# State-space output stage of a hybrid layer: scaling by the reciprocal root on TensorE, norm weight in the PSUM copy

## The edit

VectorE no longer scales y. It writes two sets of diagonal tiles, `rsdD[0]` with `rsd` rounded to bf16 and `rsdD[1]` with the remainder, for all chunks at once. TensorE multiplies each 128x128 block of y by both, accumulating in PSUM, which transposes and scales. A PSUM tile now holds one feature block j for 512 tokens; the copy out multiplies by the norm weight, which is one value for each partition there (`snwT`). VectorE copies the even j, ScalarE the odd. In part 1 the turn of the second token tile is interleaved with the projection of the first. `norm_squares(2, 0)`, `norm_sums(2, 0)`, `norm_rstd(2, 0)` and `norm_scale(2, 0)` move to later places in their engines' programs. The norm weight is loaded as 8 rows and turned with the other columns, where it was broadcast over all partitions before.

```diff
 TensorE
             def ssd_out(M):
                 w = M.w
-                for c in range(M.NCK):
-                    for g in range(2):
-                        bt = begin("yt%d" % g, w, c).bitcast(BF16)
-                        e.wait_ge(*at("yn", w, c, g))
-                        for j in range(4):
-                            ins = e.transpose(bt[:, j * 128:(j + 1) * 128], M.T_yn[g][:, j * 128:(j + 1) * 128], identB)
-                        ins.then_inc(*inc("f_yt%d" % g, w, c))
-                e.wait_ge(*at("yT0", w, M.NCK - 1))
-                e.wait_ge(*at("yT1", w, M.NCK - 1))
-                outproj_ssd(M, [M.yT[:, j, :] for j in range(8)])
+                def turned(tl, j):
+                    bk = begin("yt" + "ab"[j % 2], w, tl, j)
+                    for cc in range(4):
+                        c = tl * 4 + cc
+                        yj = M.yz[j // 4][:, c, (j % 4) * 128:(j % 4 + 1) * 128]
+                        ins = acc(bk[:, cc * 128:(cc + 1) * 128], [(yj, M.rsdD[0][:, c, :]), (yj, M.rsdD[1][:, c, :])])
+                    ins.then_inc(*inc("f_yt", w, tl, j))
+
+                e.wait_ge(*at("rsdD", w))
+                for j in range(8):
+                    turned(0, j)
+                for tl in range(M.NTL):
+                    e.wait_ge(*at("yT0", w, tl, 6))
+                    e.wait_ge(*at("yT1", w, tl, 7))
+                    for m in range(8):
...
+                        outproj_tile(M, 4, m, tl, 8, 512, [M.yT[:, j, :] for j in range(8)])
+                        if tl + 1 < M.NTL:
+                            turned(tl + 1, m)
+                        if w == 1 and (tl, m) in ((0, 5), (1, 0)):
+                            norm_sums(2, tl, sq8)
...
                 for g in range(2):
                     ssd(M, g)
-                if M.w == 1:
-                    norm_sums(2, 0, sq8)
                 ssd_out(M)
 ScalarE
                 for g in range(2):
                     ssd(M, g)
-                if w == 1:
-                    norm_squares(2, 0)
...
                 e.activation(M.rsd, M.sst, AF.Exp, scale=-0.5).then_inc(*inc("rsd", w))
+                for tl in range(M.NTL):
+                    for j in range(1, 8, 2):
+                        e.wait_ge(*at("f_yt", w, tl, j))
+                        e.activation(M.yT[:, j, tl * 512:(tl + 1) * 512], banks.of("yt" + "ab"[j % 2], w, tl, j), AF.Copy,
+                                     scale=snwT[:, j:j + 1]).then_inc(*inc("yT1", w, tl, j))
+                    if w == 1 and tl == 0:
+                        norm_squares(2, 0, sq8)
                 if w == 1:
                     norm_rstd(2, 0)
-                for c in range(M.NCK):
-                    e.wait_ge(*at("f_yt1", w, c))
-                    e.copy(M.yT[:, 4:8, c * 128:(c + 1) * 128], ...)
             norm_apply(2, 0)
             norm_mod(2, 1)
 VectorE
                 e.wait_ge(*at("rsd", w))
-                for c in range(NCK):
-                    for g in range(2):
-                        if c > 0:
-                            e.wait_ge(*at("f_yt%d" % g, w, c - 1))
-                        e.scalar_tensor_tensor(M.T_yn[g], M.yz[g][:, c, :], M.rsd[:, c:c + 1],
-                                               snw_bc[:, g * 512:(g + 1) * 512], ALU.mult, ALU.mult).then_inc(*inc("yn", w, c, g))
-                        if g == 0:
-                            e.wait_ge(*at("f_yt0", w, c))
-                            e.tensor_copy(M.yT[:, 0:4, c * 128:(c + 1) * 128], ...).then_inc(*inc("yT0", w, c))
-                if w == 1:
-                    norm_scale(2, 0)
-                outproj_ssd(M)
+                e.tensor_copy(M.rsdh, M.rsd).then_inc(*inc("rsdh", w))
+                e.wait_ge(*at("rsdh", w))
+                ident = identB.unsqueeze(1).to_broadcast([128, NCK, 128])
+                e.tensor_tensor(M.rsdl, M.rsd, M.rsdh, ALU.subtract).then_inc(*inc("rsdl", w))
+                e.tensor_tensor(M.rsdD[0], ident, M.rsdh.unsqueeze(2).to_broadcast([128, NCK, 128]), ALU.mult)
+                e.wait_ge(*at("rsdl", w))
+                e.tensor_tensor(M.rsdD[1], ident, M.rsdl.unsqueeze(2).to_broadcast([128, NCK, 128]), ALU.mult) \
+                    .then_inc(*inc("rsdD", w))
+
+                def even_tile(tl, j):
+                    e.wait_ge(*at("f_yt", w, tl, j))
+                    e.tensor_scalar(M.yT[:, j, tl * 512:(tl + 1) * 512], banks.of("yt" + "ab"[j % 2], w, tl, j), snwT[:, j:j + 1], None,
+                                    ALU.mult).then_inc(*inc("yT0", w, tl, j))
+
+                for j in range(0, 8, 2):
+                    even_tile(0, j)
+                for tl in range(M.NTL):
+                    for m in range(8):
+                        residual((1, w, 4, m, tl), 1, m, M.v, M.T0, tl)
+                        if tl + 1 < M.NTL and m % 2 == 0:
+                            even_tile(tl + 1, m)
+                        if w == 1 and (tl, m) == (0, 7):
+                            norm_scale(2, 0)
+                        if w == 1 and (tl, m) == (1, 0):
+                            norm_scale(2, 1)
```

More of the change, by code:

```diff
@@ L175, in program @@
             "rec": "Srec", "str": "Sst", "bb": "eL", "yin": "yadd", "byf": "t1", "byb": "t2",
-            "bz": "zs", "yt0": "yT0", "yt1": "yT1", "yo0": "yst0", "yo1": "yst1"})
+            "bz": "zs", "yta": "yT0", "ytb": "yT1", "yo0": "yst0", "yo1": "yst1"})
         A = Room(sb, 0, SB_BYTES)
@@ L206, in program @@
         ARENA = SB_BYTES - arena0
-        BC_BYTES = 9 * 512
+        BC_BYTES = 512
         FA = Room(sb, arena0, ARENA - BC_BYTES)
-        bcT = view(sb, arena0 + ARENA - BC_BYTES, 1124, F32)
-        rowtab = hT[:, 6:8, :].bitcast(F32).rearrange("p k t -> p (k t)")[:, 0:1360]
+        bcT = view(sb, arena0 + ARENA - BC_BYTES, 108, F32)
+        rowtab = hT[:, 6:8, :].bitcast(F32).rearrange("p k t -> p (k t)")[:, 0:336]
         wa2 = cst[:, 128:384].bitcast(BF16)
@@ L247, in program @@
         negm = [cstb[:, (9 + d) * 128:(10 + d) * 128].unsqueeze(1).to_broadcast([128, 4, 128]) for d in range(2)]
[L248 to L254, removed]
+        dsk_bc = bcT[:, 0:16]
+        dtb_bc = bcT[:, 16:48]
+        a_bc = bcT[:, 48:80]
+        dskF = bcT[:, 80:88]
+        dskH = bcT[:, 88:92].bitcast(BF16)
+        dskL = bcT[:, 92:100]
+        snwT = bcT[:, 100:108]
         REF = 64
@@ L329, in __init__ @@
                 self.T_junk = MA.take(512, BF16)
-                if is2d:
-                    self.ssacc = MA.take(2 * NCK, F32, 256)
                 assert MA.off <= o_oT
@@ L345, in __init__ @@
                 self.T_xw = [[MM.take(512, BF16) for _ in range(2)] for _ in seqs]
-                if not is2d:
-                    self.ssacc = MM.take(2 * NCK, F32, 256)
                 MA.off = o_set[0]
@@ L355, in __init__ @@
                 self.T_t2 = spare.take(512, F32)
+                self.ssacc = (MA if is2d else MM).take(2 * NCK, F32, 256)
                 self.dskD = spare.take(2 * 4 * 128, BF16).rearrange("p (n j f) -> p n j f", n=2, j=4)
-                MA.off = o_set[0]
+                MA.off = o_set[1]
                 self.yT = MA.take(8 * NT, BF16).rearrange("p (j t) -> p j t", j=8)
[L359 to L362, removed]
+                MA.off = o_front
+                self.rsdD = [MA.take(NCK * 128, BF16).rearrange("p (c f) -> p c f", f=128) for _ in range(2)]
+                MM.off = MM_ph
+                self.sst = MM.take(NCK, F32, 256)
+                self.rsd = MM.take(NCK, F32, 256)
+                self.rsdh = MM.take(NCK, BF16, 256)
+                self.rsdl = MM.take(NCK, F32, 256)
                 if is2d:
@@ L570, in outproj_gla @@
                         outproj_tile(M, 0, m, tl, 8, 512, [M.oT[:, j, :] for j in range(8)])
[L572 to L579, removed]
             def mixer_front(M):
@@ L811, in ssd_out @@
                 w = M.w
-                for c in range(M.NCK):
-                    for g in range(2):
-                        bt = begin("yt%d" % g, w, c).bitcast(BF16)
-                        e.wait_ge(*at("yn", w, c, g))
-                        for j in range(4):
-                            ins = e.transpose(bt[:, j * 128:(j + 1) * 128], M.T_yn[g][:, j * 128:(j + 1) * 128], identB)
-                        ins.then_inc(*inc("f_yt%d" % g, w, c))
-                e.wait_ge(*at("yT0", w, M.NCK - 1))
-                e.wait_ge(*at("yT1", w, M.NCK - 1))
-                outproj_ssd(M, [M.yT[:, j, :] for j in range(8)])
-            e.wait_ge(*at("consts", 2))
+                def turned(tl, j):
[12 more added lines that the diff above has]
+                    for m in range(8):
+                        if tl == 0 and m % 4 == 0:
+                            e.wait_ge(*slots.landed(("wo", w, 4, m // 4)))
+                        outproj_tile(M, 4, m, tl, 8, 512, [M.yT[:, j, :] for j in range(8)])
[3 more added lines that the diff above has]
+                            norm_sums(2, tl, sq8)
```

(33 more changed lines are left out.)

## What the kernel has to compute

```python
def _rmsnorm(x, w):
    y = x * lax.rsqrt(jnp.mean(x * x, axis=-1, keepdims=True) + EPS)
    return y * w

y = y_f + flip(y_b) + xs * d_skip[:, None]
y = _rmsnorm(y.reshape(b, l, SSD_INNER) * silu(z), ssd_norm_w)     # SSD_INNER = 1024
out = jnp.concatenate([o, y], axis=-1) @ w_out
x = x + g2 * out
h = _rmsnorm(x, norm_ffn2) * (1 + sc3) + sh3                       # feeds the second SwiGLU
```

## The kernel as it stood

| what | value |
|---|---|
| time before, median of 3 executions | 1632.48 us (1631.94 to 1634.25) |
| the profiled execution's own time; its span | 1634.05 us; 1632.5 us |
| TensorE busy (matmul) | 1404.7 us, 86% of the span |
| VectorE, ScalarE, GpSimd busy | 41%, 40%, 13% |
| TensorE's share of the chain that ended last | 69% |
| mean of one VectorE tensor_tensor, 128x512 (L1409) | 708 ns |
| mean of one VectorE residual from PSUM, 128x512 (L1162) | 751 ns |
| mean of one ScalarE 128x512 out of PSUM (L916) | 597 ns |

### One profiled run, no edit

One profiled execution on the slowest core, in us unless ns is written; L12 is line 12 of the kernel. 1 busy time (PEld: TensorE's weight loads), 2 busy tenths in 40 slices (PEclk: granted clock), 3 DMA queues, 4 the chain that ended last, 5 costly groups with the idle time before them and its releaser, 6 DMA issues.

```text
span 1632.5 us, 25424 instructions; the slowest of 8 cores (1619.4 to 1632.5 us)
## 1 busy us (share of the span) xinstructions
PE 1404.7 (86%) x8637; PEld 732.1 (45%) x8774; DVE 672.1 (41%) x1328; ACT 647.8 (40%) x1460; POOL 205.4 (13%) x202
## 2 busy tenths in 40 slices
PE   4689999999977878588888996798649999999996
PEld 4344444444434454444444455445424444444444
DVE  2411112111466464746665428715866222221124
ACT  2811111101656365526776146636646211111035
POOL 1110111110212221111111103004000000000000
PEclk9799999999989998889999999899969999999998
DMA  9939767785567951353333522010403343334503
GB/s 235 147 37 119 102 92 92 86 106 54 54 79 100 127 85 27 50 65 46 46 47 53 65 39 40 2 26 1 53 1 51 41 55 50 45 34 49 53 3 152
DMA packets 186692, 106.60 MB, mean 65 GB/s; under 512 B 77622, under 2 KB 183367, under 8 KB 186568
## 3 DMA queue, kind: packets, MB, share of 16 engines
q0 software_dynamic: 172320, 85.24, 42.8%
q1 hardware_dynamic: 14248, 19.73, 3.7%
HBM read 179.70 MB, written 10.49 MB: 116 GB/s over the span
## 4 chain that ended last, share of the span: by engine, by line
PE 69%; DVE 10%; issue 7%; ACT 6%; DMA 5%; SPq 1%; DVEq 0%; POOL 0%; ACTq 0%; POOLq 0%
PE PS L490 63%; DVE SB L1370 2%; DMA SB<-ffn_w_in 2%; DMA SB<-xin 2%; ACT SB L1024 2%; DVE SB L1381 2%; DVE SB L1409 1%; DMA SB<-w_mod 1%; PE PS L769 1%; PE PS L506 1%; PE PS L817 1%; DVE SB L1427 1%; ACT SB L890 1%; ACT SB L958 1%; SPq L1631 1%
## 5 line engine op out<-in xcount | busy, mean ns | idle before, releaser
L490 PE MATMUL PS<-SB 128*128 128x512 bf16 (+4 forms) x5832 | 1141.4, 352 | 57.6 <-DVE SB L1285 8.6
L490 PEld LDWEIGHTS PS<-SB 128*128 128x128 bf16 x5948 | 526.7, 99 | 647.4 <-issue 100.0
L1169 DVE TENSOR_TENSOR SB<-SB,PS 128x512 bf16<-128x512 f32 x132 | 90.5, 688 | 371.0 <-PE PS L490 362.5
L916 ACT ACTIVATE SB<-PS 128x512 f32<-128x512 f32 x132 | 78.5, 597 | 375.9 <-PE PS L490 375.9
L1162 DVE SCALAR_TENSOR_TENSOR SB<-PS,SB 128x512 f32<-128x512 f32 x96 | 71.7, 751 | 211.3 <-PE PS L490 211.3
L890 ACT ACTIVATE SB<-SB 128x512 bf16<-128x512 f32 x96 | 54.0, 621 | 170.0 <-DVE SB L1162 170.0
L1024 ACT ACTIVATE SB<-PS,SB 128x128 f32<-128x128 f32 x384 | 108.7, 375 | 31.0 <-DVE SB L1409 27.2
L1532 POOL DMA_DIRECT2D SB<-ffn_w_in x44 | 38.7, 885 | 466.4 <-PE PS L490 361.1
L1409 DVE TENSOR_TENSOR SB<-SB 128x512 bf16<-128x512 f32 x96 | 67.0, 708 | 21.8 <-ACT SB L1024 19.5
L1532 POOL DMA_DIRECT2D SB<-w_in x52 | 46.3, 898 | 197.0 <-PE PS L490 197.0
L1156 DVE TENSOR_TENSOR SB<-SB 128x512 f32<-128x512 f32 x96 | 61.0, 688 | 23.9 <-ACT SB L896 23.1
(11 more groups left out here) (147 smaller groups left out, 1180.9 us busy)
## 6 DMA issues: line engine op xcount, KB each, us to landing
SB<-ffn_w_in POOLq DMA_DIRECT2D x44, 512.0 KB, 9.6
SB<-w_mod POOLq DMA_DIRECT2D x18, 1024.0 KB, 16.3
SB<-ffn_w_out POOLq DMA_DIRECT2D x16, 704.0 KB, 8.2
SB<-w_in POOLq DMA_DIRECT2D x16, 512.0 KB, 8.7
SB<-w_in POOLq DMA_DIRECT2D x8, 1024.0 KB, 10.1
SB<-w_out POOLq DMA_DIRECT2D x8, 1024.0 KB, 9.9
SB<-xin SPq DMA_DIRECT2D x12, 512.0 KB, 20.1
SB<-w_in POOLq DMA_DIRECT2D x24, 256.0 KB, 6.6
```

The costliest lines, as they stand in the source:

```text
L490: ins = e.matmul(out, lhsT, rhs, start=(i == 0), stop=(i == last))
L916: e.activation(tmp[n % 3], banks.of("g", i, b, jj, t), AF.Silu).then_inc(*inc("sgt", i, b, jj, t))
L1169: e.tensor_tensor(actT[:, 2 * b + jj, t * 512:(t + 1) * 512], tmp[n % 3], banks.of("u", i, b, jj, t), ALU.mult).then_inc(*inc("actT", i, b ...
```

## Expected

The prediction took a chain of VectorE scaling, TensorE turning and a copy to bound the kernel around the change; 4.8 us saved in part 0 and 1 in part 1, nearly 6, gave 1627.0 us, range 1621.5 to 1632.5.

## On the chip

Run time went down by 1.0%.

The kernel with the change took 1617.12 and 1617.26 us, beside 1631.94 to 1638.39 us for the kernel before (median 1633.37). The ratio is 0.9898, with a 95% interval of 0.9874 to 0.9922: about 16.6 us less.

A forecast was written before the change was run, and what follows sets the result against it.

The forecast's parts named there:

- a saving of nearly 6 us: Whole kernel: 4.8 us from part 0 and 1 us from part 1, giving 1627.0 us.
- about 4.8 us saved: Part 0, output stage: projection starts near 693.8 instead of 697.0 and needs 13.8 us instead of 15.5.
- 9.4 us from root to projection: Part 0: about 2 us of VectorE products, about 6 of turns, 1.3 for the last copy with its handoff.
- the old projection as 15.5 us: Part 0: the projection needs 13.8 us instead of 15.5 with the clock already raised.
- 15 us would be won at the projection's start and lost again: Part 1: TensorE stands about 9 us for tile 1's squares; about 2 of 15 us are left.
- a net gain near 1 us: Part 1: about 2 us left, less about 1 for the clock falling in TensorE's stall.
- The feared slower end: Clock falls in part 1's stall, part 0's turns run wholly at half clock, longer wait for squares: 1637 us; slower 0.05.

The follow-up runs named there:

- shifted run: The changed kernel with 8 matmuls of 512 columns of constants added ahead of part 1's mixer, result overwritten; 1619.68 to 1637.87 us, ratio 0.9937.

## Looking back

### Why the prediction was wrong

It said 1627.0 us, 1621.5 to 1632.5, from a saving of nearly 6 us; the change saved 16.6 (ratio 0.9898, interval 0.9874 to 0.9922) and ended near 1617. Two steps failed: the saving in part 0 was mis-sized, and the work behind the change was put at nothing.

- **The main cause of the measured gain is the output stage of part 0.** With the new stage in part 0 alone the kernel took 1619.2 to 1622.3 us, ratio 0.9934, two thirds of the gain. The stage itself fell from 31.2 to 23.9 us on the slowest cores, 7.3 us. VectorE's scaling, TensorE's turn and the copies stood in a chain chunk by chunk, 12.3 us from the root to the projection; now two products make the diagonal tiles and TensorE runs 64 matmuls without a break, 8.2 us. The projection then ran at a granted clock of 1.00, where it had begun at the lower level: from its first matmul to its last residual 14.1 us instead of 17.3.
- **The step "about 4.8 us saved" in part 0 was mis-sized; it measured 7.3.** The prediction put 9.4 us from root to projection (2 for the products, 6 for the turns, 1.3 for the last copy). The products took 2.0, turns and last copy together 6.2 instead of 7.3: the chain gave 4.1 us and not 3.2. And it took the old projection as 15.5 us by a window that ended before its last matmuls; from the first matmul to the last residual it was 17.3, so the clock gave back 3.2 us and not 1.7. The low clock has a price of its own: on one core of the kernel with part 1's new stage alone, the old stage of part 0 took 29.3 us instead of 30.9 to 31.0, with the same turns and a granted clock of 0.92 instead of 0.83 behind them.
- **In part 1 the mechanism came as foretold, with twice the gain.** The prediction said that 15 us would be won at the projection's start and lost again, as the norm of token tile 0 had been moved behind the last copy, and TensorE needs the squares of tile 1 one output tile later; a net gain near 1 us. Measured from the sum of squares, the projection began 16.4 us earlier. TensorE then stood 6.37 us, the sums took 4.0 us instead of 1.7, the clock in that stretch was 0.67 and 0.92 in the next 13 us. Behind the sums 3.2 us were left, and the stretch to the end of the second SwiGLU's input fell from 287.1 to 285.0 us, a gain of 2.2 before rounding. With the norm of tile 0 spread over the first half, and the work of TensorE the same, that stretch took 275.9 us and the kernel 1607 to 1612, ratio 0.9868: the stall costs 9 us. With part 1's new stage alone the kernel took 1625.1 to 1626.5 us, ratio 0.9964.
- **A term was missing: the work behind the change, here 2.8 us.** The mixer of part 1, whose code isn't touched, fell from 481.9 to 482.2 us on all cores to 479.0 to 480.4. With the new stage in part 0 it was 479.1 to 480.9 us with that stage alone, 479.1 to 479.9 on seven cores with the norm of tile 0 spread, and 479.1 to 481.3 on six cores with both stages and the old start and layout; the three other cores of these kernels took 486.4, 496.2 and 498.0, the last two at a granted clock of 0.91. With the old stage no core came below 481.7 (with part 1's stage alone, or with TensorE's waits partly filled). It is the clock, by the place of its falls: a run of 22 matmuls that the other engines wait for took 6.0 us before and 4.3 after, on all eight cores, with the same work on the other engines, since before a fall of the clock lay on it. That is 1.7 of the 2.8 us; the rest is spread over the mixer. And it is no steady gain: 8 matmuls more (1.7 us) ahead of this mixer made it 482.4 to 485.6 us instead of 480.8, with a fall on another such run on all cores, and the kernel 1620 us and more. That the falls depend on how the work lies against the gate's own rhythm is argued from this. The Trainium skill, "TensorE: Matmul & The Clock Gate", Part 1, calls the window in which activity is watched free-running, not restarted with a kernel. The shifted run agrees, in that the place of the work matters. But all cores of before had the same length and the fall on the same run, though they entered this mixer up to 12.6 us apart, so where the falls lie isn't left to chance either; what ties them to the work isn't shown.
- **The rest isn't shown to come from the change.** The last stretch fell from 148.6 to 146.9 us on the slowest cores, but the kernel before with matmuls added in part 0 alone had 146.7 to 146.9 as well. The first SwiGLU, untouched, was 370.3 us on the slowest core before and 368.2 after; over all cores and kernels it ranged from 357.7 to 372.6 us. Both together are nearly 4 us of the 16.8 between the two profiles, and their cause stays open. So the 11 us that the prediction lacked are 2.5 in part 0, 1.2 in part 1, 2.8 in the mixer of part 1, nearly 4 in these two stretches and under 1 in the mixer of part 0; without the last two groups the time would have come out near 1621, at the lower edge of the range. That it fell further isn't shown to be the new stage's doing.
- The feared slower end was a late rise of the clock in part 0, with the turns at half clock throughout. It didn't come for the projection, which ran at 1.00 on every core of every kernel with the new stage. But the rise came later in the turns on four cores with that stage alone, and their stage took 25.4 to 25.5 us instead of 23.9.

Left open: with the old start and layout, both new stages gave a ratio of 0.9943 (0.9915 to 0.9971) and not 0.9898 (0.9874 to 0.9922). Part of that is one execution with two cores at a granted clock of 0.91; the others lie about 3 us above the change, an amount that a late rise of the clock in part 0 and a fall in the mixer behind it give on the cores that have them (25.4 and 480.8 us instead of 23.9 and 479.1). Whether the start or the layout brings these about wasn't separated.

### What to carry to other kernels

When a chain of small steps on three engines becomes one dense run on TensorE, count both the chain and the clock of what follows it, and take the old length of what follows from its first to its last instruction, not from a window set by hand. When work that filled idle time is moved, follow it to its next consumer in every engine's order: here 9 us went to a norm that was placed behind the last copy, and spreading it won them back. A change of 1% in a kernel on many cores should be read stretch by stretch on all cores, since an untouched stretch moved here by 2 to 5 us, by where the clock's falls lay in it.

### What the runs showed of the hardware

- The same mixer took between 479.0 and 483.9 us (the added 1.7 us taken off), and on one core 486.4, with equal work on all engines, by the place of the clock's falls: the same 22 matmuls took 4.3 us, or 6.0 where a fall lay on them. The mean granted clock doesn't tell these lengths apart (0.965 with 479.1 us, 0.968 with 481.7, 0.976 with 480.0). 1.7 us of added matmuls ahead of the mixer were enough to move a fall onto such a run on all eight cores.
- Matmuls that filled TensorE's waits only in part (5.94 us busy of 9.30, then 1.84 of 4.80) left the granted clock at 0.91 and then 0.78, and it was at the low level again when dense work began.
- A late rise of the clock goes with a longer stretch behind it: in the kernel with the new stage in part 0 alone, cores on which that stage took 23.8 to 23.9 us had a mixer of part 1 of 479.1 to 479.3 us, and those with 25.4 to 25.5 us had 480.8 to 480.9, with a fall on the first run of 22 matmuls. In the kernel after, and the one with the norm spread, stages of 24.4 to 24.7 us were followed by 479.8 to 480.4 us, and once by 486.4.
